# Attention and mixer of a hybrid decoder layer: order of the low halves, gating of z over four heads, output product by token tile

## The diff under test

- Start: of the 16 tiles of `edist`, the first 8 get their sum on VectorE instead of ScalarE, and one ScalarE instruction takes the absolute value of all 8; tile 6's low half goes from GpSimd to VectorE.
- Attention: in each head VectorE forms the low halves of two tiles (three in odd heads above 1) ahead of `value_low` and the scores' softmax. One `split` of ScalarE moves behind a part of the inverse. The gating of `szT` and its split into halves, which stood in one block after head 2, goes to heads 2 to 6, one pair in each.
- Merge: the turn of the last head's probabilities stands two chunks later in the first `wb` projection.
- End: alpha times x for bank 7 is now added by one TensorE product with alpha times the identity (made by GpSimd), between the output products of the last two heads; the last two heads' `project_out` go tile 0 first, then tile 1.

```diff
     halves = (slice(0, HALF), slice(HALF, P))
+    alpha_eye = c("strict")
     ident, levels = c("ident"), c("levels", LEVELS)
...
-        return POOLE if n == 3 or (4 < n < Z_TILES + 4 and n % 3 != 1) else VEC
+        return POOLE if n == 3 or (4 < n < Z_TILES + 4 and n % 3 != 1 and n != 6) else VEC
...
             pe.wait_ge(act_done, 3 * h + 1)
-            pe.wait_ge(dist_done, 18)
+            pe.wait_ge(dist_done, 10)
+            pe.wait_ge(dist_vec, H)
             if h > 0:
...
             pe.wait_ge(act_done, 3 * h + 3)
-            pe.wait_ge(dist_done, 18)
+            pe.wait_ge(dist_done, 10)
+            pe.wait_ge(dist_vec, H)
             if h > 0 and not last_head:
...
                     if h == 1:
-                        pe.wait_ge(x_added, 2 * TT)
+                        pe.wait_ge(x_added, 3)
                     project_out(h - 1, 0)
                     project_out(h - 1, 1).then_inc(proj_done, 1)
                 pe.wait_ge(mer_vec, MERGE_VEC * h)
-            project("wb", h, bank[1], rhs=(szhi, szlo), midway=(lambda: prob_turn(H - 1)) if h == 0 else None)
+            project("wb", h, bank[1], rhs=(szhi, szlo), midway=(lambda: prob_turn(H - 1)) if h == 0 else None,
+                    at=KC - 2)
             if h == 0:
...
         pe.wait_ge(mlo_set, H - 1)
-        for t in range(TT):
-            project_out(H - 2, t)
+        project_out(H - 2, 0)
+        pe.wait_ge(alpha_set, 1)
+        mm(bank[7][:], alpha_eye, x_nat[:, 1, 512:D], start=False, stop=False, skip_group_check=True)
         pe.wait_ge(mlo_set, H)
-        for t in range(TT):
-            project_out(H - 1, t).then_inc(mixed, 1)
+        project_out(H - 1, 0).then_inc(mixed, 1)
+        project_out(H - 2, 1)
+        project_out(H - 1, 1).then_inc(mixed, 1)
...
-        for n in range(TT * H):
+        for n in range(H, TT * H):
             act.wait_ge(wide_done, n // 4 + 1)
             A(edist[:, n], bank[3 + n // 4][:, (n % 4) * P:(n % 4 + 1) * P], ACT.Abs,
               bias=ngc[:, n:n + 1]).then_inc(dist_done, 1)
         for n in range(2):
             A(qd1[:, 4 * n:4 * n + 4].rearrange("p h c -> p (h c)"), bank[5 + n][:], ACT.Exp).then_inc(dist_done, 1)
-        act.wait_ge(dist_done, 18)
+        act.wait_ge(dist_vec, H)
+        A(edist[:, 0:H], edist[:, 0:H], ACT.Abs).then_inc(dist_done, 1)
+        act.wait_ge(dist_done, 11)
         A(edist[:], edist[:], ACT.Exp, scale=-1.0).then_inc(dist_done, 1)
...
         query_key(1, 1)
-        split(ATT_TILES + 10)
         for j in range(GROWS):
             rows = halves[0] if j == GROWS - 1 else slice(0, P)
             for g in range(4):
                 act.wait_ge(inv_mm, 12 * j + g + 1)
                 A(heads(W, g)[rows], by_half(bank[W_BANK[g]])[rows], ACT.Copy).then_inc(inv_act, 1)
+            if j == 1:
+                split(ATT_TILES + 10)
             if j < GROWS - 1:
...
         gate_out(2)
-        for n in range(4):
-            act.wait_ge(rms_vec, n + 5)
-            A(pair(szhi, n), pair(szT, n), ACT.Copy).then_inc(szhi_set, 1)
         for h in range(3, H):
             attend(h)
+            if h < 7:
+                act.wait_ge(rms_vec, h + 2)
+                A(pair(szhi, h - 3), pair(szT, h - 3), ACT.Copy).then_inc(szhi_set, 1)
...
             if h == 0:
-                for s in range(2):
-                    A(bank[6 + s][:], x_nat[:, 1, s * 512:(s + 1) * 512], ACT.Copy, scale=ALPHA).then_inc(x_added, 1)
+                A(bank[6][:], x_nat[:, 1, 0:512], ACT.Copy, scale=ALPHA).then_inc(x_added, 1)
             split(number["wa", h] + 4)
...
             split_low(n)
+        pool.wait_ge(early_in, 32)
+        nc.gpsimd.tensor_scalar(alpha_eye, ident, ALPHA, None, ALU.mult).then_inc(alpha_set, 1)
         pool.wait_ge(wide_done, 4)
...
             dve.wait_ge(key_done, h + 1)
-            dve.wait_ge(dist_done, 19)
+            dve.wait_ge(dist_done, 12)
             for t in range(TT):
...
                                       ALU.mult, ALU.mult))
+        for n in range(H):
+            dve.wait_ge(wide_done, n // 4 + 1)
+            v.tensor_scalar(edist[:, n], bank[3 + n // 4][:, (n % 4) * P:(n % 4 + 1) * P], ngc[:, n:n + 1], None,
+                            ALU.add).then_inc(dist_vec, 1)
         convolve(2, 0)
+        split_low(6)
         for h in range(1, H):
...
             first = ATT_TILES + 4 * h
+            odd = h % 2 == 1 and h > 1
             if h != 1:
                 split_low(first + 4)
+                split_low(first + 5)
+                if odd:
+                    split_low(first + 6)
                 if h > 0:
                     value_low(h - 1)
-                split_low(first + 5)
             dve.wait_ge(score_done, h + 1)
...
                 value_low(0)
-            split_low(first + 6)
+            if not odd:
+                split_low(first + 6)
             dve.wait_ge(exp_set, h * 2 + 2)
...
                     v.tensor_tensor(pair(oT, n), pair(oT, n), pair(osq, n), ALU.mult).then_inc(rms_vec, 1)
-            if h == 2:
+            if 3 <= h < 7:
+                n = h - 3
+                dve.wait_ge(szhi_set, n + 1)
+                v.tensor_tensor(pair(szlo, n), pair(szT, n), pair(szhi, n).bitcast(F32), ALU.subtract).then_inc(
+                    szlo_set, 1)
+            if 2 <= h < 6:
+                n = h - 2
                 dve.wait_ge(z_set, H)
-                for n in range(4):
-                    dve.wait_ge(rms_vec, n + 1)
-                    v.scalar_tensor_tensor(pair(szT, n), pair(oT, n), normw[:], pair(szT, n), ALU.mult,
-                                           ALU.mult).then_inc(rms_vec, 1)
-                for n in range(4):
-                    dve.wait_ge(szhi_set, n + 1)
-                    v.tensor_tensor(pair(szlo, n), pair(szT, n), pair(szhi, n).bitcast(F32),
-                                    ALU.subtract).then_inc(szlo_set, 1)
+                dve.wait_ge(rms_vec, 4 + n)
+                v.scalar_tensor_tensor(pair(szT, n), pair(oT, n), normw[:], pair(szT, n), ALU.mult,
+                                       ALU.mult).then_inc(rms_vec, 1)
         value_low(H - 1)
```

More of the change, by code:

```diff
@@ L260, in build @@
     whi_set, wlo_set = sem("whi_set"), [sem("wlo_vec_set"), sem("wlo_pool_set")]
+    dist_vec = sem("dist_vec")
     wab_hi_set, wab_lo_set, ab_done, ab_set = sem("wab_hi_set"), sem("wab_lo_set"), sem("ab_done"), sem("ab_set")
@@ L291, in build @@
     log_done, sco_set, before_set = sem("log_done"), sem("sco_set"), sem("before_set")
-    ready, x_added, x1_added = sem("ready"), sem("x_added"), sem("x1_added")
+    alpha_set, ready, x_added, x1_added = sem("alpha_set"), sem("ready"), sem("x_added"), sem("x1_added")
     ln_scaled, ln_pool = sem("ln_scaled"), sem("ln_pool")
```

## The program it belongs to

```python
def token_mixer(x, ...):
    proj = x @ w_in            # q_a k_a v_a q_b k_b v_b z_b a b gate_a gate_b
    y_a = moba_attention(heads_a(q_a), heads_a(k_a), heads_a(v_a))    # 256 tokens: one block, causal softmax
    y_b = gated_delta_net(q_b, k_b, v_b, z_b, a_b, b_b, ...)          # decays exp(diff), state scan, RMS, silu(z)
    merged = sigmoid(gate_a) * (y_a @ w_branch_a) + sigmoid(gate_b) * (y_b @ w_branch_b)
    return merged @ w_out
...
    mix = token_mixer(x, ...)
    x = layer_norm(DEEPNORM_ALPHA * x + mix, ln1_g, ln1_b)
    x = layer_norm(DEEPNORM_ALPHA * x + moe_ffn(x, ...), ln2_g, ln2_b)
```

## Where the time went without the edit

| | |
|---|---|
| time, median of 3 runs | 882.5 us (882.21 to 882.97) |
| the profiled execution's own time | 881.19 us |
| its span in the trace | 879.4 us |
| granted clock, mean over the span | 0.992 |
| PE busy | 856.8 us (97%) |
| DVE busy | 377.7 us (43%) |
| ACT busy | 313.3 us (36%) |
| POOL busy | 53.3 us (6%) |

### Its profile

The page is one execution under the profiler, slowest core; times in us unless marked ns, Lnnn a source line. Parts: engine busy times, 40 slices in busy tenths (PEclk is TensorE's granted clock), DMA queues, the critical chain, the costliest instruction groups (busy, mean ns, idle before and its releaser), DMA issues.

```text
span 879.4 us, 14425 instructions
## 1 busy us (share of the span) xinstructions
PE 856.8 (97%) x5572; PEld 586.9 (67%) x5572; DVE 377.7 (43%) x751; ACT 313.3 (36%) x588; POOL 53.3 (6%) x32
## 2 busy tenths in 40 slices
PE   8999999999999999899999999999999999999995
PEld 8899999999998999775454454545454545454442
DVE  5798996556636555542122122212222221222114
ACT  4855564455546443531122121222222222222122
POOL 1455300000000000200000000000000000000001
PEclk9999999999999999899999999999999999999998
DMA  9956385176569755739899999999999999999971
GB/s 257 248 148 179 89 210 110 48 185 176 143 216 335 228 169 182 312 142 356 357 393 409 375 385 413 411 424 422 423 421 422 423 421 422 421 423 420 421 324 50
DMA packets 134708, 261.94 MB, mean 298 GB/s; under 512 B 14240, under 2 KB 107136, under 8 KB 110080
## 3 DMA queue, kind: packets, MB, share of 16 engines
q1 hardware_dynamic: 134656, 261.21, 80.9%
HBM read 259.74 MB, written 1.44 MB: 297 GB/s over the span
## 4 chain that ended last, share of the span: by engine, by line
PE 83%; DVE 7%; ACT 3%; SPq 2%; DMA 2%; issue 2%; POOL 0%; DVEq 0%; ACTq 0%; POOLq 0%
PE bank L966 25%; PE bank L539 20%; PE bank L1009 13%; PE bank L937 8%; PE bank L945 7%; DVE wlo L1517 3%; DMA mixw<-in_w_in 2%; PE bank L884 2%; ACT whi L1090 1%; PE bank L982 1%; PE bank L987 1%; SPq L462 1%; PE bank L929 1%; PE bank L765 1%; PE bank L614 1%
## 5 line engine op out<-in xcount | busy, mean ns | idle before, releaser
L966 PE MATMUL bank<-ring,xg 128*64 128x512 f32 x1024 | 225.2, 592 | 0.0
L966 PEld LDWEIGHTS bank<-ring,xg 128*64 128x64 f32 x1024 | 73.5, 137 | 145.7 <-issue 145.6
L539 PE MATMUL bank<-xhi,whi 128*128 128x256 f32 x512 | 148.5, 290 | 2.3 <-DVE wlo L1517 1.4
L539 PE MATMUL bank<-xlo,whi 128*128 128x256 f32 x512 | 144.8, 283 | 0.0
L539 PE MATMUL bank<-xhi,wlo 128*128 128x256 f32 x512 | 144.7, 283 | 0.0
L1090 ACT ACTIVATE whi<-mixw 128x1024 fp32r<-128x1024 f32 x96 | 100.8, 1055 | 64.2 <-PE bank L539 55.0
L1009 PE MATMUL bank<-ring,hidT 128*64 128x512 f32 x512 | 116.9, 598 | 0.0
L1517 DVE TENSOR_TENSOR wlo<-mixw,whi 128x1024 fp32r<-128x1024 f32 x79 | 102.3, 1302 | 29.8 <-ACT whi L1090 29.5
L1909 DVE SCALAR_TENSOR_TENSOR yr<-bank,wslot,yr 128x512 fp32r<-128x512 f32 x64 | 48.0, 751 | 144.2 <-ACT yr L1423 144.2
L539 PEld LDWEIGHTS bank<-xhi,whi 128*128 128x128 f32 x512 | 98.0, 191 | 3.6 <-issue 3.2
L1890 DVE TENSOR_TENSOR hid<-gact,bank 128x256 f32<-128x256 f32 x32 | 19.9, 623 | 186.7 <-ACT gact L1413 186.7
(11 more groups left out here) (290 smaller groups left out, 961.6 us busy)
## 6 DMA issues: line engine op xcount, KB each, us to landing
ring<-in_w_gate_e SPq DMA_DIRECT2D x64, 1024.0 KB, 8.5
ring<-in_w_up_e SPq DMA_DIRECT2D x64, 1024.0 KB, 10.6
ring<-in_w_down_e SPq DMA_DIRECT2D x64, 1024.0 KB, 10.2
mixw<-in_w_in SPq DMA_DIRECT2D x72, 512.0 KB, 5.2
mixw<-in_w_branch_b SPq DMA_DIRECT2D x8, 512.0 KB, 4.3
mixw<-in_w_branch_a SPq DMA_DIRECT2D x8, 512.0 KB, 4.2
mixw<-in_w_out SPq DMA_DIRECT2D x8, 512.0 KB, 5.0
x_nat<-in_x SPq DMA_DIRECT2D x2, 512.0 KB, 4.3
```

The source lines that it names most:

```text
L539: last = mm(dst, left[l], right[r], start=start and n == 0, stop=stop and n == 2, skip_group_check=True)
L966: last = mm(bank[0][64 * a:64 * a + 64, :], tokens[:, k, 64 * a:64 * a + 64], ring[:, slot + 3 * a:slot + 3 * a + 2, k * FE:(k + 1) * FE], ...
```

## A guess before measuring

TensorE, busy 856.8 of 879.4 us, was taken to set the end. Gains of 0.4 (start), 1.2 (attention) and 0.5 us (mixer's end) sum to 2.1 us off 882.5: 880.4 us, within 878.4 to 882.6.

## Timing with the edit

The edit saved 0.63% of the run time.

| | before | after |
|---|---|---|
| time, median | 882.52 us (882.21 to 882.97, 4 runs) | 877.02 us (876.64 to 877.44, 4 runs) |
| the profiled execution's own time | 881.19 us | 876.64 us |
| its span | 879.4 us | 874.9 us |
| granted clock, mean | 0.992 | 0.992 |
| PE busy | 856.8 us | 855.1 us |

The ratio of the times is 0.9937 (95% interval 0.992 to 0.9955): 5.5 us faster by the medians, 4.5 us between the two profiled spans. No engine has notably less to do; TensorE waits less.

The account below looks back on a forecast made before the run.

Parts of the forecast that it names:

- the attention's term: Attention heads: low halves first and gating spread over four heads take most of 2.0 us of TensorE waits; 1.2 us gained.
- TensorE sets the end, and only its waits count: Whole kernel: TensorE is busy 856.8 of 879.4 us; other engines' work counts only where TensorE waits for it.
- the direction of the last softmax: Attention, last head: its softmax comes one subtraction later and may give back some of the 1.2 us.
- The spread gating: Attention: gating spread over four heads, counted with the low halves in the 1.2 us gain.
- The start: Tile 6's low half, waited for 0.9 us, comes sooner from VectorE; 0.4 us gained.
- the price that the prediction named: Start: VectorE makes tile 6's low half in front of a convolution the next projections need; net gain still 0.4 us.
- The mixer's end: Tile 1's products go behind tile 0 (1.4 us), the identity product ahead (0.86 us); tile 0 ready 0.5 us earlier.
- The clock was expected to fall again: Behind the mixer's end: the clock falls around the idle stretch again, as about 2 us of idle time remain.
- the case with the full clock kept: Mixer's end: if the shorter idle stretch kept the full clock, the time would come near 878 us.
- The slower case of the prediction: Start and attention: loaded VectorE costs TensorE about 2 us net, half regained at the end: about 884.5 us; slower 0.08.

## Review

### Why the prediction was wrong: the attention's term was less than a quarter of its size

**TensorE sets the end, and only its waits count: right.** PE was busy for 856.8 us before and 855.1 us after, VectorE for 377.7 and 380.4 us. The change won 5.5 us (882.52 to 877.02 us) almost without changing any engine's work.

**The main cause is the order of VectorE's instructions in an attention head.** VectorE runs its program in order. Before, the second low half of a head stood behind `value_low`, and `value_low` waits until ScalarE has copied the previous head's values. VectorE stood idle there, with a subtraction behind it that needed nothing from that copy. VectorE's waits from 203 to 268 us in the kernel before:

```profile
DVE yalo L1666 <- ACT yahi L1188: 28.8, 5, 7.8
```

and in the changed kernel:

```profile
DVE yalo L1682 <- ACT yahi L1197: 21.2, 6, 6.1
DVE smx L1707 <- ACT prob L1218: 3.2, 3, 1.1
DVE wlo L1528 <- ACT whi L1097: 2.3, 3, 1.0
```

29 of 65 us were idle in front of `value_low`. One such place in the kernel before, whose low half ended at 223.54 us and released a product of TensorE at 223.68:

```profile
221.98 0.42 DVE L1666 TENSOR_TENSOR yalo<-bank,yahi 128x256 fp32r<-128x256 f32 x1 [7.84 <-ACT yahi L1188]
222.32 1.22 DVE L1517 TENSOR_TENSOR wlo<-mixw,whi 128x1024 fp32r<-128x1024 f32 x1
```

With only this order changed in the kernel before, it took 877.01 us against 882.34 us, and with only this order put back in the changed kernel it took 882.21 us. Everything else in the change nets to about nothing: the order alone and the whole change both come to 877.0 us. With just the second low half moved, and the third left where it was also in odd heads, it took 876.91 us against 881.33 us: one subtraction of 1.2 us out of the line is enough to cover waits of 0.4 us.

**The attention was put at 1.2 us; by the starts of the same TensorE instructions in both programs it gave 5.3 us. This is the step that failed, and in three ways.**

First, the direction of the last softmax. The prediction had it come one subtraction later, since a third low half now stands ahead of it, and give some of the gain back. It came 1.1 us earlier, counted from `yalo`. Head 7 on VectorE before:

```profile
262.30 0.42 DVE L1666 TENSOR_TENSOR yalo<-bank,yahi 128x256 fp32r<-128x256 f32 x1 [5.81 <-ACT yahi L1188]
262.64 1.22 DVE L1517 TENSOR_TENSOR wlo<-mixw,whi 128x1024 fp32r<-128x1024 f32 x1
263.77 0.55 DVE L1678 SCALAR_TENSOR_TENSOR score<-bank,const 128x384 f32<-128x384 f32 x1
...
265.08 1.22 DVE L1517 TENSOR_TENSOR wlo<-mixw,whi 128x1024 fp32r<-128x1024 f32 x1
...
266.63 0.34 DVE L1690 TENSOR_SCALAR prob<-prob,smx 128x256 f32<-128x256 f32 x1
```

and after:

```profile
259.18 0.42 DVE L1682 TENSOR_TENSOR yalo<-bank,yahi 128x256 fp32r<-128x256 f32 x1 [2.19 <-ACT yahi L1197]
259.52 0.55 DVE L1697 SCALAR_TENSOR_TENSOR score<-bank,const 128x384 f32<-128x384 f32 x1
...
261.98 0.17 DVE L1707 RECIPROCAL smx<-smx 128x2 f32<-128x2 f32 x1 [1.05 <-ACT prob L1218]
...
262.38 0.35 DVE L1710 TENSOR_SCALAR prob<-prob,smx 128x256 f32<-128x256 f32 x1
```

From `yalo` to the end of the second `prob` it is 4.67 us before (262.30 to 266.97) and 3.55 us after (259.18 to 262.73). The low halves that stood between now run in the idle time ahead of `yalo`. The second one, between the maxima and the reciprocal, had been nearly free: ScalarE takes the exponentials at that time, and VectorE now waits 1.05 us for them. What the prediction missed is that the idle time stands in front of `yalo` (5.81 us), so work moved ahead of it cost nothing here.

Second, two waits were left out of the sum: 0.8 us for the last head's probabilities and 0.3 us for a turned tile. In the kernel before:

```profile
PE bank L658 <- DVE prob L1690: 0.8, 1, 0.8
PE bank L712 <- ACT qkT L1195: 0.3, 1, 0.3
```

Both are gone in the changed kernel, and also with VectorE's order alone. With the 1.8 us for low halves, the listed waits of this stretch are 2.9 us. The later turn of the last probabilities is not what removed the first: with the old order and the later turn TensorE waited 0.8 us for ScalarE's copy of them.

Third, a listed wait is less than what it costs. TensorE around such a wait in the kernel before:

```profile
222.99 0.28 PE L539 MATMUL bank<-xhi,wlo 128*128 128x256 f32 x1
223.68 0.36 PE L539 MATMUL bank<-xhi,whi 128*128 128x256 f32 x1 [0.41 <-DVE wlo L1517]
```

A product takes 0.28 us in the trace but the next one starts 0.12 us behind it, since they overlap. The wait is counted from the end of the last product. From its start at 222.99 to the next at 223.68 it is 0.69 us, and 0.12 would have been usual: 0.57 us are lost where 0.41 are listed. The same 0.16 us on seven waits make 1.1 us, and with the 2.9 us listed that is 4.0 us of the 5.3. Laid start against start, the product at each of the seven waits comes 0.57, 0.45, 0.62, 0.57, 0.50, 0.56 and, at the last probabilities, 0.99 us (listed at 0.84) closer to the one ahead of it than before, 4.3 us in all. Of the other 1.0 us, 0.4 lie in the product right behind such a wait, 0.4 at the turns of the probabilities in between, where the profile lists no wait, and 0.2 us at the first output product; why these moved is not shown.

The Trainium skill's page Perfetto Trace Analysis says of the Tensor engine, in its section on the tensor engine instruction, that the reported end is estimated from the instruction's size; this trace agrees in so far as products of one kind overlap their successors by 0.16 us. The Trainium skill's page TensorE: Matmul & The Clock Gate, in the section Step-by-step: what each phase is for, puts it that the drain of one matmul overlaps the fill of the next, while a single one can't hide its drain. By that rule each wait here pays about the overlap once more, and the 0.57 us lost for 0.41 us listed agree in kind.

Of the 5.3 us VectorE's order has most: with it as the only change the product of the last probabilities came 4.64 us earlier.

**The spread gating and the later turn gave little.** With the gating back in one block the kernel took 878.08 us, 1.1 us more than the changed kernel, with overlapping intervals; the trace gives 0.4 us of it to the block. With the old order put back under the later turn nothing of the gain was left (882.21 us).

**The start was put at a gain of 0.4 us; it lost 0.7 us at tile 6.** The low half of tile 6 does come sooner from VectorE. But it stands ahead of a convolution, and waits there itself for ScalarE's high half; the convolution, which had started at 33.02 us before, started at 35.20 us, and TensorE waited 1.55 us for it where it had waited 0.88 us for GpSimd. That is the price that the prediction named and counted too low. With the start put back the kernel took 875.47 us, 1.5 us below the changed kernel, and its trace wins 0.6 us at this place. It wins 0.9 us more in the inverse, where TensorE stopped for 0.72 us in the changed kernel and for 0.26 to 1.08 us in the three experiments that kept the new start, and not at all in the four kernels with the old one. The profile names nothing that this stop waited for, and its cause stays open.

**The moved split of ScalarE was given no term, and the wait that fell away behind it won those 0.7 us back.** TensorE in the first level of the inverse before, and ScalarE ahead of its copies for it:

```profile
145.89 2.08 PE L765 MATMUL bank<-W,inverse 64*64 64x64 f32 x64 [0.58 <-ACT W L1263]
```

```profile
144.41 1.06 ACT L1090 ACTIVATE whi<-mixw 128x1024 fp32r<-128x1024 f32 x1 [0.70 <-DMA mixw<-in_w_in]
145.38 1.19 ACT L1263 ACTIVATE W<-bank 128x256 f32<-128x256 f32 x4
```

ScalarE stood 0.70 us at a load and then rounded that tile, while TensorE needed the copies behind it. In the changed kernel the split stands behind them, this wait is gone, and TensorE is 0.05 us ahead there after having been 0.68 us behind. With VectorE's order alone, where the split is not moved, TensorE waited 0.54 us. The wait depends on when the load lands: with just the second low half moved, the split unmoved too, it did not occur. The split was not changed by itself in any run.

**The mixer's end was put at 0.5 us, and the mechanism and its size held.** TensorE's turn of tile 0 moved by 0.5 us against the output product of head 6, and the product with the identity cost 0.86 us, by which the idle stretch is shorter on top of that 0.5 us (3.35 to 1.99 us). The clock was expected to fall again, and it did, after 1.99 us of idle time in place of 3.35 us, so the case with the full clock kept, put near 878 us, did not arise. With the end put back the kernel took 878.05 us, 1.0 us above the changed kernel, with intervals that just overlap.

**The sum** is then, in the profiled executions: start +0.7, inverse +0.2 (-0.7 in its first level, +0.9 in its second), attention -5.3, mixer's end -0.5, router +0.4: -4.5 us of span. The medians are 5.5 us apart; the profiled execution of the kernel before was 1.3 us below its median and that of the changed kernel 0.4 us below, which is the difference. The slower case of the prediction, about 2 us lost in waits and a half regained, adds up to 884.0 us and not to the 884.5 us given; it did not occur.

### What to carry to other kernels

In an engine that runs in order, look for its longest waits even if it is far from being the bottleneck, and ask what stands behind them that could already run: here 29 us of VectorE's idle time stood ahead of a subtraction that TensorE waited for, and moving one line won 0.5% (881.33 to 876.91 us). Cost a wait of a pipelined engine by the distance of starts against the usual spacing and not by the listed idle time, and count every wait of the chain that the moved work shortens. Placing work ahead of a chain was free here where the engine idled there: the same move at the start, ahead of a convolution and behind a wait of its own, lost 0.7 us. Follow a loss of this kind through the next stages too: here it was made up 100 us later by a wait that fell away.

### What the runs showed of the hardware

The stretch at 1.2 GHz behind the mixer's end lasted 6.83 us in the kernel before, in the changed kernel and in four of the experiments, and 10.24 us in the two with the old order and with the old end put back. It came with an idle stretch of 1.99 us just as with one of 3.35 us. One execution with the start put back had a span of 870.5 us at a mean granted clock of 0.997, where its others had 873.6 to 873.9 us at 0.992 to 0.993: this execution at the higher clock was 3 us faster, which is more than the whole forecast of this change. With the old order put back one of ten executions had 0.997 too, and the shortest span of them, 877.5 us. The Trainium skill's page TensorE: Matmul & The Clock Gate, in the section What's actually happening, gives the clock gate two states, 1.2 and 2.4 GHz, and the traces of this case agree: every stretch in them is granted at 0.5 or at 1.
